# Output projections of three attentions: four blocks begun inside the attention instead of two or none

**Profiler page.** How to read it: one execution, slowest core, us unless ns; L and a number is a source line. 1 busy time by engine, 2 the same in 40 slices (tenths; PEclk the granted TensorE clock), 3 DMA queues, 4 the chain that set the end, 5 groups by cost and what they waited for, 6 DMA issues and landing times.

```text
span 2916.3 us, 41332 instructions
## 1 busy us (share of the span) xinstructions
PE 2792.1 (96%) x14371; PEld 2321.4 (80%) x14371; DVE 1778.1 (61%) x2765; ACT 1115.9 (38%) x1869; POOL 161.0 (6%) x205
## 2 busy tenths in 40 slices
PE   7998999999788999999998999999999998999998
PEld 6886788888776788887887888888888886788886
DVE  6775577675764677667884653453446554564645
ACT  5554322224664322233433332231224665352432
POOL 4121000001110000000210000000000000000000
PEclk8999999999999999999998999999999999999999
DMA  3211345452001354532751111112111000232221
GB/s 129 65 44 65 117 173 174 172 175 78 30 30 58 144 179 168 182 135 73 156 124 47 44 65 65 58 65 66 53 56 44 16 30 22 73 101 87 96 91 66
DMA packets 75217, 263.70 MB, mean 90 GB/s; under 512 B 8496, under 2 KB 10800, under 8 KB 73264
## 3 DMA queue, kind: packets, MB, share of 16 engines
q1 hardware_dynamic: 70880, 249.99, 25.4%
q0 software_dynamic: 4176, 11.63, 2.2%
HBM read 247.87 MB, written 2.10 MB: 86 GB/s over the span
## 4 chain that ended last, share of the span: by engine, by line
PE 67%; issue 15%; DVE 10%; ACT 4%; DVEq 1%; POOLq 1%; POOL 0%; ACTq 0%
PE psum L1944 18%; PE psum L1945 17%; PE psum L1946 17%; PE psum L2343 2%; PE psum L2094 2%; DVE work L1471 1%; ACT work L1101 1%; PE psum L2072 1%; PE psum L2073 1%; PE psum L2074 1%; DVE w_lo L1299 1%; ACT sw_pt L1113 1%; DVE work L1589 1%; DVE neg_max L1832 1%; PE psum L2331 1%
## 5 line engine op out<-in xcount | busy, mean ns | idle before, releaser
L1944 PE MATMUL psum<-hx_hi,w_hi 128*128 128x512 f32 x1568 | 624.6, 398 | 3.9 <-DVE hx_lo L1583 1.2
L1945 PE MATMUL psum<-hx_lo,w_hi 128*128 128x512 f32 x1568 | 622.0, 397 | 0.0
L1946 PE MATMUL psum<-hx_hi,w_lo 128*128 128x512 f32 x1568 | 621.3, 396 | 0.0
L759 ACT ACTIVATE w_hi<-w_raw 128x1024 fp32r<-128x1024 f32 (+1 forms) x328 | 344.8, 1051 | 516.8 <-PE psum L1946 210.2
L1299 DVE TENSOR_TENSOR w_lo<-w_raw,w_hi 128x1024 fp32r<-128x1024 f32 (+1 forms) x328 | 398.2, 1214 | 189.1 <-ACT w_hi L759 171.7
L1946 PEld LDWEIGHTS psum<-hx_hi,w_lo 128*128 128x128 f32 x1568 | 295.1, 188 | 72.0
L1944 PEld LDWEIGHTS psum<-hx_hi,w_hi 128*128 128x128 f32 x1568 | 295.3, 188 | 62.9 <-DVE hx_lo L1583 4.6
L1945 PEld LDWEIGHTS psum<-hx_lo,w_hi 128*128 128x128 f32 x1568 | 295.1, 188 | 47.5
L1944 PE MATMUL psum<-a_hi,w_hi 128*128 128x512 f32 (+1 forms) x656 | 234.5, 358 | 9.6 <-DVE a_lo L1411 8.9
L1945 PE MATMUL psum<-a_lo,w_hi 128*128 128x512 f32 (+1 forms) x656 | 234.5, 357 | 0.0
L1946 PE MATMUL psum<-a_hi,w_lo 128*128 128x512 f32 (+1 forms) x656 | 234.3, 357 | 0.0
(11 more groups left out here) (310 smaller groups left out, 4925.1 us busy)
## 6 DMA issues: line engine op xcount, KB each, us to landing
mod_w<-in_w_mod SPq DMA_DIRECT2D x96, 512.0 KB, 3.7
w_raw<-in_fup SPq DMA_DIRECT2D x88, 512.0 KB, 4.6
w_raw<-in_cup SPq DMA_DIRECT2D x88, 512.0 KB, 3.6
w_raw<-in_fdown SPq DMA_DIRECT2D x32, 512.0 KB, 4.8
w_raw<-in_cdown SPq DMA_DIRECT2D x32, 512.0 KB, 3.7
sw_vb<-tap_prod POOLq DMA_DIRECT2D x29, 391.5 KB, 5.3
w_raw<-in_da_qkv SPq DMA_DIRECT2D x18, 512.0 KB, 3.7
w_raw<-in_fdown SPq DMA_DIRECT2D x16, 384.0 KB, 3.1
```

The source lines that it names most:

```text
L759: r = act.activation(w_hi[:, off:off + n], w_raw[:, raw:raw + n], ACT.Copy)
L1944: pe.matmul(dst, wh, xh, start=first, stop=False)
L1945: pe.matmul(dst, wh, xl, start=False, stop=False)
L1946: return pe.matmul(dst, wl, xh, start=False, stop=last)
```

**Starting point.**

- median of 3 runs: 2914.1 us (2911.41 to 2917.41)
- time of the profiled execution: 2918.27 us
- its span: 2916.3 us
- mean granted TensorE clock: 0.979
- PE busy: 2792.1 us (96%)
- DVE busy: 1778.1 us (61%)
- ACT busy: 1115.9 us (38%)
- three products with `o_hi`, `o_lo` (L1944 to L1946, x544 each, also used by feed-forward parts): 219.4, 218.0, 217.9 us

**Computes.**

```python
x = x + diff_attention(...)        # 8 heads of 128 features, o.reshape(B, S, 1024) @ da_w_o
x = x + swa_sink_attention(...)    # 16 heads of 64 features,  o.reshape(B, S, 1024) @ sw_w_o
y = windowed_gqa(...)              # 16 heads, window and 256 context keys, @ w_o_2
x = x + g1 * y
```

**Patch.** Blocks 0 to 3 of each of the three output projections are begun inside the attention, with the feature tiles that are ready there: tiles 0 to 6 in the first, 0 to 5 in the second and third. After the attention only tile 7 (first) or tiles 6 and 7 (second, third) of the four blocks remain. In the first, blocks 0 and 1 stay as they are; blocks 2 and 3 come on either side of the last `turn_outputs`. In the others block 0 takes steps at p = 27 to 31, block 3 six steps at p = 32 between turn(31) and values(31), blocks 1 and 2 follow after the loop. For this the weights of blocks 2 and 3 are split inside the attention (head 7, slots 0 and 1; or p = 22, 24, 28, 30 for all four instead of p = 26, 30 for two), the splits at the head of the linear stage go, the mark `s_mm` is raised two values of p earlier, and PE waits for the tiles' own `olo` counts.

```diff
+        OUT_SPLITS = (22, 24, 28, 30)
 # ACT, split()
-                back = 1 if st["kind"] in wide or (isinstance(bi, int) and bi < 2 and st["before"]["kind"] in wide) else 3
-                if st["kind"] not in wide and isinstance(bi, int) and bi < 2 and st["before"]["kind"] == "heads":
+                back = 1 if st["kind"] in wide else 3
+                if st["kind"] not in wide and isinstance(bi, int) and bi < 2 and st["before"]["kind"] in wide:
                     back = bi + 1
 # ACT and DVE, linear()
-                if st["before"]["kind"] in ("heads", "kv", "q"):
-                    split(st, 2, 2)
                 elif nb == 8:
                     for s in range(4):
-                        ahead(s, 0)
+                        if s or st["before"]["kind"] not in ATTENTION:
+                            ahead(s, 0)
                         evac(s, s, 0)
 # ACT and DVE, heads()
                 for i in range(4):
                     slot(7, 1, i, more=False, new=False)
+                    if i < 2:
+                        split(st["after"], i + 2, i + 2)
 # ACT and DVE, swa()
-                    if p in (26, 30):
-                        split(st["after"], p // 30, p // 30)
+                    if p in OUT_SPLITS:
+                        split(st["after"], OUT_SPLITS.index(p), OUT_SPLITS.index(p))
 # PE
-                elif k == 0:
-                    pe.wait_ge(s_swt[st["before"]["tag"]]["olo"], 16)
+                else:
+                    pe.wait_ge(s_swt[st["before"]["tag"]]["olo"], 8 * (k // 4) + 4 * (k // 2 % 2) + 4)
+            def begun(st, s, k0, k1):
+                if k0 == 0:
+                    start(st, s)
+                for k in range(k0, k1):
+                    operand(st, k)
+                    step(st, s, k)
             def linear(st):
-                pair(st, st.get("ready", 0), st["k"])
-                for s in (2, 3):
-                    ...
+                if st["before"] is not None and st["before"]["kind"] == "heads":
+                    for s in range(4):
+                        begun(st, s, 7, 8)
+                elif st["before"] is not None and st["before"]["kind"] == "q":
+                    for s in range(4):
+                        begun(st, s, 6, 8)
 # PE, heads(), the end
                 values(31, 1, 3)
+                pe.wait_ge(S["ex"], 64)
+                begun(st["after"], 2, 0, 7)
                 turn_outputs(7)
+                begun(st["after"], 3, 0, 7)
 # PE, swa()
-                            if m % 4 == 2 and p % 2 == 0 and x == 0:
+                            if m % 4 == 1 and p % 2 == 0 and x == 0:
                                 r.then_inc(s_mm, 1)
                     if m < 13:
                         project(m + 3, k0, k0 + 2)
+                    elif 27 <= p < 32:
+                        if p == 27:
+                            pe.wait_ge(S["pje"], 16)
+                        first = (0, 1, 2, 4, 5, 6)[p - 27]
+                        begun(st["after"], 0, first, (0, 1, 2, 4, 5, 6)[p - 26])
+                    elif p == 32:
+                        pe.wait_ge(S["ex"], 64 if st["ctx"] else 30)
+                        begun(st["after"], 3, 0, 6)
                     if parts:
                         values(p - 1, 0)
+                wo = st["after"]
+                pe.wait_ge(S["ex"], 64 if st["ctx"] else 32)
+                begun(wo, 1, 0, 6)
+                begun(wo, 2, 0, 6)
```

More of the change, by code:

```diff
@@ L162, in make_plan @@
     return stages
+ATTENTION = ("heads", "kv", "q")
 def trig_split(period):
@@ L2045, in pair @@
                     step(st, 1, k)
-            def linear(st):
-                pair(st, st.get("ready", 0), st["k"])
-                for s in (2, 3):
-                    start(st, s)
-                    for k in range(st["k"]):
-                        step(st, s, k)
+            def begun(st, s, k0, k1):
[4 more added lines that the diff above has]
+                    step(st, s, k)
+            def linear(st):
+                if st["before"] is not None and st["before"]["kind"] == "heads":
[4 more added lines that the diff above has]
+                        begun(st, s, 6, 8)
+                else:
+                    pair(st, st.get("ready", 0), st["k"])
+                    for s in (2, 3):
+                        start(st, s)
+                        for k in range(st["k"]):
+                            step(st, s, k)
                 if st["nb"] > 4:
```

**Predicted.** PE, 67% of the chain, was taken to bound the kernel, with idle PE time at three seams to win. Terms 5.1 + 6.1 + 7.8 = 19.0 us off the 2914.1 us median gave 2895.1, forecast as 2895, range 2887 to 2904.

**Outcome.** The kernel now needs 0.61% less time.

The changed kernel takes 2895.9 us (2894.4 to 2897.1), the kernel before 2914.0 us (2911.4 to 2917.4): ratio 0.9939, 95% interval 0.9923 to 0.9954, so 17.8 us less (13.4 to 22.4). Timed a second time the ratio was 0.9931 (0.9914 to 0.9949). Forecast: 2895.0 us, 19.0 us less. The profiled execution took 2895.21 us, its span 2893.2 us, mean granted clock 0.983 (0.979 before).

A forecast was written before the change was run, and what follows sets the result against it.

The forecast's parts named there:

- the three terms: Gains at the ends of the first, second and third attention: 5.1, 6.1 and 7.8 us.
- First attention, delay of 2.1 us: Two splits added in head 7, slots 0 and 1, make the rest of the first attention 2.1 us late.
- The 4.28 us gap gone, the new wait of 1.9 us before block 4: First attention's end: PE's 4.28 us wait goes; PE instead waits 1.9 us for block 4's split weights.
- Behind it blocks come every 5.63 us whatever happened before: Output projections: blocks behind block 4 keep a 5.63 us pace, so its earlier start ends the kernel equally earlier.
- Second attention, delay of 3.5 us: Changed splits at p = 22, 24, 26 and 28 make the second attention 3.5 us later (1.0 to 6.9).
- The steps at p = 27 to 31 at 0 us: Second attention: block 0's 18 matmuls stand where PE waits for ACT anyway: 0 us, up to 4.2 uncovered.
- the middle: Second attention's end: gain 6.1 us, between 7.3 at full clock and 5.0 if the clock falls as before.
- Third attention, +0.5 us late: Splits and PE's steps together make the third attention 0.5 us later (-1.4 to +3.2).
- The first (clock stays up, splits partly hidden, 24 us): All three attention ends stay at 2.4 GHz, splits partly hidden: gain 24 us, 2890; chance 16%.
- The second (upper ends): All three seams: splits at their upper ends, block 0's steps not covered: gain 10.4 us, 2904; chance 18%.
- The third (low clock through the begun blocks): TensorE stays at 1.2 GHz through the four begun blocks after each attention: slower, 2944; chance 3%.
- The fourth: Begun blocks wait so long that they run after `o_lo` anyway, only splits remain: +6 us, 2920; chance 3%.

The follow-up runs named there:

- the single changes: Three kernels, each the kernel before with the change in one attention only: ratios to before 0.9984 (first), 0.9976 (second), 0.9982 (third).
- the kernel with the earlier splits: Changed kernel with DVE's split halves one step later and block 4 + s split between block s's evacuation and its square on DVE: 0.9916 to before, median 2885.9 us.
- the splits alone: Changed kernel with its splits kept in place but all begun matmuls moved back behind the attentions: ratio to before 0.9990.
- the late halves: Changed kernel with DVE's half of each split inside the attentions one step behind ACT's half: ratios to before 0.9909 and 0.9922, medians 2887.6 and 2893.2 us.

**Why the prediction was right, point by point.**

The total came out (2895.0 and 2895.9), and so did the three terms: 5.1, 6.1, 7.8 forecast, 4.1, 5.6, 8.0 in the mean of the profiles (3.8, 5.7, 7.3 by the nearer count), and all inside the intervals of the single changes. Those intervals are wide, and within the terms some steps held and others failed and cancelled: that the total came out within 1 us is in part luck.

- **First attention, delay of 2.1 us: twice too large, and right in the mean only through the clock.** Counted from the last head's first maxima, those of slot 1 came 1.9 us late (forecast 2.0), those of slot 2 2.1 us (forecast 2.7; ACT's copy for the second split began about 1 us sooner than I had it), and values(29) 1.1 us (forecast 2.1): more slack lies between the maxima and the values than I had counted. Seven executions have the splits in slots 0 and 1. In the four without a spell of low clock between 264 and 272 the turn came 1.1 us late in every one, in the three with one 2.7, 2.7 and 3.8.
- **The 4.28 us gap gone, the new wait of 1.9 us before block 4: right.** It was 1.79 us in every execution that had this order. From the turn to block 4's start it is 17.8 us in all three profiles with the change; the forecast had 18.1 (before, 25.3).
- **"Behind it blocks come every 5.63 us whatever happened before, so an earlier start of block 4 is an earlier end": this step failed, by 1.1, 0.6 and 1.0 us at the three seams.** It holds for PE. But DVE now has four banks within 2.1 or 4.2 us instead of one every 5.63 us, and it needs 3.90 us for a block (addition to `X`, wait for ACT's square, its addition, wait for ACT's half of the next split, 1.23 us of split). In the changed kernel's second execution the evacuations behind the first follow each other and none waits for PE, not even the last, whose block PE had finished 1 us earlier:

```profile
310.98 0.69 DVE L1374 TENSOR_TENSOR X<-psum,X 128x512 f32<-128x512 f32 x1
315.16 0.69 DVE L1374 TENSOR_TENSOR X<-psum,X 128x512 f32<-128x512 f32 x1
318.38 0.16 DVE L1231 TENSOR_SCALAR tok_ms<-psum 128x4 f32<-128x4 f32 x1 [1.15 <-PE psum L1979]
```

  PE's last matmul of block 7 began at 313.78. The kernel before already had such a burst, of blocks 0 to 2, with no wait for PE:

```profile
289.09 0.69 DVE L1372 TENSOR_TENSOR X<-psum,X 128x512 f32<-128x512 f32 x1
```

  But from block 3 on every evacuation had waited for PE (0.59, then 1.81 us), so DVE had caught up, and block 4 to marker took 25.9 us; now it takes 27.0. In the second seam it takes 26.5 (25.9 before), in the third 27.0 (26.0), at 3.97 us a block: PE's last matmul at 2496.54, the last evacuation at 2498.01, marker at 2501.29. The next limit behind the one removed was DVE's chain, and I had priced only its first link. In the kernel with the earlier splits it is no limit any more: the last evacuation waits 1.40 us for PE.
- **Second attention, delay of 3.5 us: right** (3.9 by the markers; 3.6 to 4.1 behind turn(22) in all seven executions with these splits). Its parts hold too. At turn(26), turn(27) and turn(29) the changed kernel's second execution was 2.6, 1.4 and 3.4 us late: +2.6 for p = 22 and 24 (forecast 2.5), -1.2 for p = 26 (-1.3), +2.0 for p = 28 (2.3). The steps at p = 27 to 31 at 0 us: no cost shows, the second stretch with them thrown away equals that without; but the clock was higher there (0.94 and 0.89), so a small cost that the clock gave back isn't excluded. The clock, "the middle" between falling and not: it fell in two of three executions (0.58 from 904 to 908 in the one shown), with a tail of 47.9 us, and not in the third, 46.4 us. The difference is 1.5 us; I had put it at 2.3.
- **Third attention, +0.5 us late: wrong sign.** The turn comes 1.7 us *earlier* than without the change, 1.0 by the nearer count. The stated lower bound of -1.4 does not follow from its own parts, which give -2.8 + 0.7 = -2.1. With the splits alone the turn comes +1.4 us late, +0.4 by the nearer count, too little to tell from 0; with the begun matmuls the clock stayed at 1.00 in the last 60 us of the loop. Without them values(30) took 3.39 to 3.64 us in three of five executions, at half clock; with matmuls in the gaps, begun or thrown away, some 1.97 us in all nine. The tail gained 6.3 us, forecast 8.3, of which DVE's chain is 1.1 us and the rest that the profile shown in front had a tail 1.1 us above the mean of the four (55.5 and 54.4). So the turn, 2.2 us earlier than forecast, and the tail, 2.0 us longer, cancelled. The range's upper end for this seam ("10 if slow spells inside the loop go too") had named the mechanism.
- **The rivals.** The first (clock stays up, splits partly hidden, 24 us) is how the clock went at the third seam, though the gain there was 8.0 and not 9.5 us; its total is what the late halves bring: 22.7 to 26.5 us by the three ratios. The second (upper ends) matches the first seam's size, 4.0 us, and is far under the others. The third (low clock through the begun blocks) did not come in any execution: the clock was higher with the added matmuls, not lower. The fourth is excluded, the steps ran where they should.
- **The account of the gain was the weak point.** I had called idle time filled the whole of it and the clock an "open term" of 2.3 us at one seam. Yet the sum priced every matmul behind the seams at 0.234 us against seams that had run some 33 of them at 0.43 (my own count, in rival 3), so 5 to 6 us of clock were in it unnamed. The runs agree: filling the gaps with work that is thrown away gives 6 us over the splits alone and 8.7 over the kernel before, while the mean clock at the three ends goes from 0.91, 0.89 and 0.98 to 1.00. The rest of the 18 us, 9 to 12, I put down to the work brought forward; that is a difference and was not measured by itself.

The advice that I cited to leave no long idle gap (the Trainium skill, "TensorE: Matmul & The Clock Gate", section "Why this matters for your kernels") names long gaps. At the first seam of the kernel before the trace agrees: the clock fell inside the 4.28 us wait, in six of six executions, which I had not seen when I wrote that the trace shows a fall without a long gap. That is true of the second seam, and in the changed kernel it fell at 266.3, 2 us behind a wait of 1.38 us, in a stretch in which PE was busy for 3.82 of 4 us; no gap in the 10 us ahead of it was longer. In the second and third attention, where no wait near a fall is longer than 2 us, the mean clock at the end was higher with matmuls in the gaps (0.94 to 1.00 against 0.89, and 1.00 against 0.94 to 0.98). Nearer to this case is the Trainium skill's "Perfetto Trace Analysis", section "Matmul Optimizations", by which matmuls should run back to back in batches since the engine scales its power with its use; the run with all gaps filled agrees, 0.9970.

What stays open: why the same program falls to low clock at 266 in one execution and not in another (six of the fourteen executions have a spell that begins between 266 and 272), and how much of the clock's share a kernel with the late halves still has to gain (its granted clock was 0.97 to 1.00 at the first seam, 1.00 at the others, so little).

**What to carry to other kernels.**

When work is moved into a gap, price three things: the gap, the chain of the engine that serves the moved results (its time per block against the new pace at which blocks are done, not only the first one), and TensorE's clock in the stretch: here the mean in the second attention's end was 0.89 with its waits empty and 1.00 with all of them filled. Where a step is split between two engines in series, try the second half one step later: here that was worth 5 us in the second attention, 1 us in the first and nothing in the third. And read a gain of 0.6% from several profiles of a stretch, counted from the last point that the change leaves alone, and from ratios, not from the difference of two executions.

**What the runs showed of the hardware.**

- **Two rates of the same matmuls at a granted clock of 1.00.** The stretch from the marker at 1625 us to the one at 2199 us has no wait of PE for 450 us and no line that differs. It took 567.2 to 567.6 us in three of the fourteen profiled executions and 574.0 to 574.2 in the other eleven, nothing between, with either kernel. Matmuls in the same 450 us, the kernel before, first and second profile (length, PE busy with its matmuls, clock, DMA share, GB/s):

```profile
1700.00:2150.00 450.00, 450.00 (x2550) 1.00 0.19 60
```

```profile
1700.00:2150.00 450.00, 450.00 (x2582) 1.00 0.19 61
```

  One every 176.5 and 174.3 ns, 1.3% apart; a group of six (three of 512 columns, three of 256) comes every 1.060 and 1.046 us. The last stretch, 380.83 us, was the same to 0.02 us in all fourteen, so it is not the whole execution that runs faster. (The stretch from 958 to 1625 us, untouched too, ranged from 665.0 to 668.7 us, without two clear values.) Its cause is not known.
- **Spells of 1.2 GHz are a matter of the single execution.** Two executions with the same instructions up to there differed by 3.4 us at the first attention's turn (241.82 and 245.20), 2.7 of them behind the last head's first maxima, one with a clock of 1.00 from 256 to 284, the other with 0.79 and 0.50 from 264 to 272. In the six executions with the 4.28 us wait of PE the clock fell inside it each time.
- **Added matmuls can make a kernel faster**: 72 of them, 16.8 us of PE time, ratio 0.9970, where the same kernel without them had 0.9990.
